# The Strassen quarter sums of the FFN weights are formed in another phase, and the convolution's running sums move from SBUF to PSUM

**Trace summary.** One profiled execution on the slowest core, in us unless ns is written; L12 is line 12 of the kernel. 1 busy time (PEld: TensorE's weight loads), 2 busy tenths in 40 slices (PEclk: granted clock), 3 DMA queues, 4 the chain that ended last, 5 costly groups with the idle time before them and its releaser, 6 DMA issues. The chain is left out here.

```text
span 3324.7 us, 47134 instructions
## 1 busy us (share of the span) xinstructions
PE 3098.3 (93%) x15816; PEld 2657.1 (80%) x15816; DVE 1927.8 (58%) x2831; ACT 1385.6 (42%) x2631; POOL 611.5 (18%) x587
## 2 busy tenths in 40 slices
PE   7999999995999788879969999999999998999999
PEld 6877877774889656658858888899999997888887
DVE  3346456463667547954455555766676664455655
ACT  3334334343778446832233322433343333334443
POOL 5353535321111056822210000000000000000000
PEclk9999999997999898989989999999999999999999
DMA  8675959577666132356764444655575555666875
GB/s 276 233 280 217 336 192 334 186 262 152 136 143 125 40 91 73 88 184 206 222 219 149 144 152 142 220 174 173 176 242 167 176 173 208 237 214 229 282 249 209
DMA packets 499889, 640.87 MB, mean 193 GB/s; under 512 B 174512, under 2 KB 299872, under 8 KB 495328
## 3 DMA queue, kind: packets, MB, share of 16 engines
q1 hardware_dynamic: 473280, 533.21, 51.1%
q0 software_dynamic: 23600, 100.80, 8.5%
q10 hardware_dynamic: 2880, 5.24, 0.4%
HBM read 461.93 MB, written 177.75 MB: 192 GB/s over the span
## 5 line engine op out<-in xcount | busy, mean ns | idle before, releaser
L65 PE MATMUL u_acc<-u_h_hi,u_w_hi 128*128 128x384 f32 (+1 forms) x1848 | 653.0, 353 | 23.9 <-DVE u_h_lo L2382 19.9
L66 PE MATMUL u_acc<-u_h_lo,u_w_hi 128*128 128x384 f32 (+1 forms) x1848 | 652.6, 353 | 0.0
L67 PE MATMUL u_acc<-u_h_hi,u_w_lo 128*128 128x384 f32 (+1 forms) x1848 | 652.6, 353 | 0.0
L65 PEld LDWEIGHTS u_acc<-u_h_hi,u_w_hi 128*128 128x128 f32 x1848 | 347.8, 188 | 49.6 <-DVE u_w_lo L2370 24.7
L66 PEld LDWEIGHTS u_acc<-u_h_lo,u_w_hi 128*128 128x128 f32 x1848 | 347.7, 188 | 24.4
L67 PEld LDWEIGHTS u_acc<-u_h_hi,u_w_lo 128*128 128x128 f32 x1848 | 347.7, 188 | 24.2
L2626 ACT CAST d_hi<-d_raw 128x896 fp32r<-128x896 f32 (+1 forms) x231 | 224.3, 980 | 282.0 <-DMA d_raw<-hid_ops 150.7
L460 DVE TENSOR_TENSOR i_w_lo<-i_raw,i_w_hi 128x2048 fp32r<-128x2048 f32 x60 | 151.1, 2518 | 303.0 <-ACT i_w_hi L332 303.0
L65 PE MATMUL d_acc<-d_hi 128*128 128x512 f32 x770 | 300.7, 391 | 16.9 <-DVE d_lo L2647 12.7
L2647 DVE TENSOR_TENSOR d_lo<-d_raw,d_hi 128x896 fp32r<-128x896 f32 (+1 forms) x231 | 252.0, 1132 | 109.1 <-ACT d_hi L2626 103.6
L66 PE MATMUL d_acc<-d_lo,d_hi 128*128 128x512 f32 x770 | 300.3, 390 | 0.0
(11 more groups left out here) (262 smaller groups left out, 5815.4 us busy)
## 6 DMA issues: line engine op xcount, KB each, us to landing
u_w_lo<-w_ops SPq DMA_DIRECT2D x264, 256.0 KB, 3.0
i_raw<-w_in_dram SPq DMA_DIRECT2D x60, 1024.0 KB, 6.9
u_w_raw<-w_ffn_dram SPq DMA_DIRECT2D x198, 256.0 KB, 3.1
d_raw<-wd_ops SPq DMA_DIRECT2D x132, 256.0 KB, 5.6
d_raw<-hid_ops SPq DMA_DIRECT2D x154, 192.0 KB, 6.1
d_raw<-w_down_dram SPq DMA_DIRECT2D x99, 256.0 KB, 5.7
i_ops<-w_ffn_dram POOLq DMA_DIRECT2D x44, 512.0 KB, 6.2
w_ops<-i_ops POOLq DMA_DIRECT2D x22, 1024.0 KB, 6.0
```

The source lines that it names most:

```text
L65: pe.matmul(out, w_hi, x_hi, start=first, stop=False, skip_group_check=resumed)
L66: pe.matmul(out, w_hi, x_lo, start=False, stop=False, skip_group_check=resumed)
L67: return pe.matmul(out, w_lo, x_hi, start=False, stop=last, skip_group_check=resumed)
```

**Old kernel.**

- Time, median of 3 runs (lowest to highest): 3319.32 us (3314.33 to 3326.24)
- The profiled execution's own time: 3326.84 us
- Its span: 3324.7 us
- Busy in the span: PE / DVE / ACT / POOL: 3098.3 / 1927.8 / 1385.6 / 611.5 us
- Mean granted TensorE clock: 0.965
- DMA packets: 640.87 MB, mean 193 GB/s

**Task.**

```python
h = rmsnorm(x, norm1_w)
proj = h @ w_in                                   # q, k, v, z, xBC, dt
q, k, v, z, xBC, dt_f, dt_b = jnp.split(proj, splits, axis=-1)
att = neighbourhood_attention(rms(q), rms(k), v, rpb)      # 8 heads of 64, window 8 x 16
xBC = jax.nn.silu(depthwise_conv(xBC, conv_w, conv_b))     # 5 taps, centred, 1,024 channels
ssm = ssd_mixer(z, xBC, ...)
x = x + jnp.concatenate([att, ssm], axis=-1) @ w_out
h2 = rmsnorm(x, norm2_w)
return x + (jax.nn.silu(h2 @ w_gate) * (h2 @ w_up)) @ w_down   # D_FF 2,816
```

**Patch.** In the projection phase GpSimd now makes only the 11 sets of the down weights, 3, 2, 2, 2 and 2 a block. The 22 sets of gate and up weights are made in the attention phase: three for each of the seven heads prepared ahead, after the copies of bands 0, 1 and 2, and one at the end. Both now overwrite the loaded quarters, load a set in one DMA, and issue the next load after two of the four sums. The order of the sums in DRAM changes, and the FFN's tables with it.

The convolution's running sum of the first two tiles of a step is in PSUM (`ps_conv`, and `ps_dt` after the dt projection has been copied out); only a third tile, in the last block, uses SBUF.

```diff
-        cy = sb("cy", [P, CB, TB])
+        cy = sb("cy", [P, TB])
+        ps_conv = ctx.enter_context(nc.psum_tensor("i_ps_conv", [P, TB], F32))
...
-        ops = sb("ops", [P, 2, 8, TB])
+        ops = sb("ops", [P, 2, 4, TB])
...
+        def conv_home(place):
+            return (ps_conv, ps_dt, cy)[place]
+        def tile_before(tb, s, place):
+            for before in range(s - 1, 3, -1):
+                if len(convs(tb, before, True)) > place:
+                    return convs(tb, before, True)[place]
+            return None if place == 2 else (tb - 2, KX - 2 + place)
...
+            def tap0(now, s, place):
+                (tb, j), before = convs(now, s, True)[place], tile_before(now, s, place)
                 b, n = j % CB, tb * (KX // CB) + j // CB
                 act.wait_ge(cx_loaded[b], 16 * (n + 1))
-                act.wait_ge(co_ready[b], n)
-                act.activation(cy[:, b], cx[:, b, 0:TB], ACT.Identity, scale=par_cols[:, j, 2:3],
+                if before:
+                    act.wait_ge(co_ready[before[1] % CB], before[0] * (KX // CB) + before[1] // CB + 1)
+                if place == 1:
+                    act.wait_ge(dt_ev_ready, now + 1)
+                act.activation(conv_home(place)[:], cx[:, b, 0:TB], ACT.Identity, scale=par_cols[:, j, 2:3],
...
-                        dve.scalar_tensor_tensor(cy[:, b], cx[:, b, t:t + TB], par_cols[:, j, 2 + t:3 + t], cy[:, b],
+                        dve.scalar_tensor_tensor(y, cx[:, b, t:t + TB], par_cols[:, j, 2 + t:3 + t], y,
...
             def token_block(tb, more, conv):
-                for n in range(OPS * tb, min(OPS * (tb + 1), 3 * FP)):
-                    if n + 1 < 3 * FP:
-                        load_ops(n + 1)
-                    make_ops(n)
+                for n in range(sum(SETS[:tb]), sum(SETS[:tb + 1])):
+                    make_set(n)
...
                         pe.wait_ge(dt_ev_ready, tb)
+                        if not isinstance(tb, int) or tb > 1:
+                            pe.wait_ge(co_ready[(KX - 1) % CB], (tb - 1) * (KX // CB))
... attention_phase
+        ops = sb("ops", [P, 2, 4, TB])
...
+            def load_set(n):
+                wait(pool, ops_stored[n % 2], 16 * (n // 2))
+                pool.dma_start(ops[:, n % 2].rearrange("p q c -> p (q c)"), w_up[n]).then_inc(ops_loaded[n % 2], 16)
+            def make_set(n):
+                buf = n % 2
+                pool.wait_ge(ops_loaded[buf], 16 * (n // 2 + 1))
+                a21, a11, a12, a22 = (ops[:, buf, q] for q in range(4))
+                pool.tensor_tensor(a22, a21, a22, ALU.add).then_inc(ops_made, 1)
+                pool.wait_ge(ops_made, 4 * n + 1)
+                pool.tensor_tensor(a21, a11, a21, ALU.subtract).then_inc(ops_made, 1)
+                if n + 1 < SETS:
+                    load_set(n + 1)
+                pool.wait_ge(ops_made, 4 * n + 2)
+                pool.tensor_tensor(a11, a22, a11, ALU.subtract).then_inc(ops_made, 1)
+                pool.wait_ge(ops_made, 4 * n + 3)
+                pool.tensor_tensor(a12, a12, a11, ALU.subtract).then_inc(ops_made, 1)
+                pool.wait_ge(ops_made, 4 * n + 4)
+                pool.dma_start(w_up_ops[n], ops[:, buf]).then_inc(ops_stored[buf], 16)
+            def head_sets(n, head):
+                for g in range(BANDS):
+                    twin_q_high(head, g)
+                    if g < 3:
+                        make_set(n + g)
...
-            pairs(pool, pair)
+            load_set(0)
+            for h in range(1, HEADS):
+                head_sets(3 * (h - 1), (h // 2, h % 2))
+            for n in range(3 * (HEADS - 1), SETS):
+                make_set(n)
... ffn_up_phase
-    SUM = {1: 1, 2: 2, 3: 0, 6: 3}
+    SUM = {1: 1, 2: 0, 3: 3, 6: 2}
... ffn_down_phase
-    SUM = {1: 1, 3: 2, 4: 0, 5: 3}
+    SUM = {1: 3, 3: 1, 4: 0, 5: 2}
```

More of the change, by code:

```diff
@@ L67, in split_products, with in_proj_phase @@
     return pe.matmul(out, w_lo, x_hi, start=False, stop=last, skip_group_check=resumed)
-def in_proj_phase(nc, x, w_in, cols, qk_w, bias_pad, copies, ident_dram, w_ffn, w_down, q_s, k_s, v_s, z_s, dtT, xbcT, xcT,
-                  w_ops, wd_ops):
+def in_proj_phase(nc, x, w_in, cols, qk_w, bias_pad, copies, ident_dram, w_down, q_s, k_s, v_s, z_s, dtT, xbcT, xcT, wd_ops):
     SLOTS = 12
@@ L92, in in_proj_phase @@
     LAST_CONVS = (3, 3, 2, 2, 3, 1, 2, 0)
-    OPS = 7
+    SETS = (3, 2, 2, 2, 2)
     with ExitStack() as ctx:
@@ L363, in h_high, with conv_silu @@
                 act.copy(h_hi[:, :, tok], h_f[:, :, tok]).then_inc(h_hi_done, 1)
-            def tap0(tb, j):
+            def tap0(now, s, place):
+                (tb, j), before = convs(now, s, True)[place], tile_before(now, s, place)
                 b, n = j % CB, tb * (KX // CB) + j // CB
                 act.wait_ge(cx_loaded[b], 16 * (n + 1))
-                act.wait_ge(co_ready[b], n)
-                act.activation(cy[:, b], cx[:, b, 0:TB], ACT.Identity, scale=par_cols[:, j, 2:3],
+                if before:
[3 more added lines that the diff above has]
+                act.activation(conv_home(place)[:], cx[:, b, 0:TB], ACT.Identity, scale=par_cols[:, j, 2:3],
                                bias=par_cols[:, j, 1:2]).then_inc(tap0_done[b], 1)
-            def conv_silu(tb, j):
+            def conv_silu(tb, j, place):
                 b, n = j % CB, tb * (KX // CB) + j // CB
@@ L376, in conv_silu @@
                 act.wait_ge(co_stored[b], 16 * n)
-                act.activation(co[:, b], cy[:, b], ACT.Silu).then_inc(co_ready[b], 1)
+                act.activation(co[:, b], conv_home(place)[:], ACT.Silu).then_inc(co_ready[b], 1)
             def squares(tb, s, u):
@@ L409, in token_block @@
                     if s > 0:
[L410 to L413, removed]
+                        for place, tile in enumerate(convs(tb, s - 1, conv)):
+                            conv_silu(*tile, place)
+                    for place in range(len(convs(tb, s, conv))):
+                        tap0(tb, s, place)
                     if s == 5:
@@ L485, in taps @@
                 for t in range(1, D_CONV):
-                    for tb, j in tiles:
+                    for place, (tb, j) in enumerate(tiles):
+                        y = conv_home(place)[:]
                         b, n = j % CB, tb * (KX // CB) + j // CB
@@ L571, in h_low @@
                     .then_inc(h_lo_done, 1)
[L573 to L586, removed]
@@ L588, in load_ops @@
-            def load_ops(n):
+            w_halves = w_down.rearrange("(h k p) c -> k p h c", h=2, p=P)
+            def load_set(n):
                 if n >= 2:
                     pool.wait_ge(ops_stored[n % 2], 16 * (n // 2))
[L592 to L597, removed]
-                buf = n % 2
[L600 to L617, removed]
@@ new lines, in load_set @@
+                pool.dma_start(ops[:, n % 2].rearrange("p (h l) c -> p h (l c)", h=2), w_halves[n]) \
+                    .then_inc(ops_loaded[n % 2], 16)
+            def make_set(n):
+                buf = n % 2
+                b11, b12, b21, b22 = (ops[:, buf, q] for q in range(4))
+                pool.wait_ge(ops_loaded[buf], 16 * (n // 2 + 1))
+                pool.tensor_tensor(b11, b12, b11, ALU.subtract).then_inc(ops_made, 1)
+                pool.wait_ge(ops_made, 4 * n + 1)
+                pool.tensor_tensor(b12, b22, b12, ALU.subtract).then_inc(ops_made, 1)
+                if n + 1 < FP:
+                    load_set(n + 1)
+                pool.wait_ge(ops_made, 4 * n + 2)
+                pool.tensor_tensor(b22, b22, b11, ALU.subtract).then_inc(ops_made, 1)
+                pool.wait_ge(ops_made, 4 * n + 3)
+                pool.tensor_tensor(b21, b21, b22, ALU.subtract).then_inc(ops_made, 1)
@@ L618, in make_ops @@
                 pool.wait_ge(ops_made, 4 * n + 4)
-                dst = w_ops[n // 2, n % 2] if n < 2 * FP else wd_ops[n - 2 * FP]
-                pool.dma_start(dst, ops[:, buf, 4:8]).then_inc(ops_stored[buf], 16)
+                pool.dma_start(wd_ops[n], ops[:, buf]).then_inc(ops_stored[buf], 16)
             def token_block(tb, more, conv):
-                for n in range(OPS * tb, min(OPS * (tb + 1), 3 * FP)):
-                    if n + 1 < 3 * FP:
-                        load_ops(n + 1)
-                    make_ops(n)
+                for n in range(sum(SETS[:tb]), sum(SETS[:tb + 1])):
+                    make_set(n)
@@ L645, in _ @@
             pool.wait_ge(consts_made, 2)
-            load_ops(0)
+            load_set(0)
             for tb in range(NTB):
@@ L649, in _ @@
             pool.wait_ge(bias_copied, 16 * 16)
-            pool.wait_ge(ops_stored[0], 16 * 17)
-            pool.wait_ge(ops_stored[1], 16 * 16)
+            pool.wait_ge(ops_stored[0], 16 * (FP // 2 + 1))
+            pool.wait_ge(ops_stored[1], 16 * (FP // 2))
         @block.tensor
@@ L730, in __init__, with attention_phase @@
         self.dt_loaded = sem("dt_loaded")
```

(38 more changed lines are left out.)

**Effect.** Slower: a run takes 1.6% more time than it did.

The changed kernel takes 3370.27 us (median of 4 runs, 3366.99 to 3381.06) against 3320.7 us (4 runs, 3314.33 to 3326.24) of the kernel before on the same chip: 1.0156 times, 95% interval 1.0126 to 1.0185. It is about 50 us slower, outside the predicted range of 3285 to 3350 us.

What follows compares the result with a forecast made beforehand. The prediction took TensorE to bound both the projection and the attention. From 3319 us it subtracted 16 us gained in the projection and added 10 us for late loads and query copies: 3313 us, range 3285 to 3350.

Steps and rivals of the forecast that it cites:

- The projection gains 16 us: Projection: TensorE's 12.6 us of waits for value evictions vanish, the 18.6 us for low parts mostly stay; about 16 us gained.
- VectorE and GpSimd hold each other up when both work in SBUF: Projection: convolution taps mostly take 741 ns but up to 4612, while GpSimd's sums stretch from 1313 to as much as 4595.
- VectorE does not suffer in the attention: Attention: VectorE's small operations never exceed 155 ns although GpSimd works beside them, so added sums should not slow it.
- GpSimd has the room: Attention: 22 sets of four 1.3 us sums make 115 us, against 13.43 us of GpSimd work per 100 us.
- The transfers cost 10 us with the late copies included: Attention: 22 sets, 46 MB, take 129 us of DMA; most should hide, leaving 10 us for late loads and query copies.
- The way to the other side: Attention: query copies queue behind sums awaiting loads; TensorE stalls 42 us in all, giving 3345 us; slower by over 0.3%: 0.32.
- The clock: A steadier clock was to give a few us, counted within the projection's gain of about 16 us.

**Why the prediction was wrong.**

The prediction set a gain of 16 us in the projection against a loss of 10 us in the attention and forecast 3313 us (range 3285 to 3350). The kernel took 3370 us, 1.0156 times the kernel before (1.0126 to 1.0185).

The main cause of the slowdown: the attention phase grew from 340.7 to 403.8 us, because GpSimd does its work in program order, and the copies of the next head's queries, which TensorE needs at the start of that head, were put behind the sets of sums and the sets' own DMA waits: TensorE waited 46.4 us for them, some at each of seven heads. With the three sets of a head moved behind the copies of bands 0, 2 and 4, instead of 0, 1 and 2, the same bytes and sums took 363.5 us and the whole kernel 1.0027 times the kernel before: 40 of the 63 us went with the order. The second cause is the sets' 46 MB against the heads' own loads; 22 loads and 22 stores of 1 MB, added to the attention of a kernel that makes no sums there, lengthened it by 32 us. In four profiles that had such transfers and next to no late copies the attention was 23 to 41 us longer than before, so 22 to 40 of the 63 us are the late copies' part.

Step by step:

- *The projection gains 16 us.* Right in size: 787.2 to 771.2 us, with TensorE's waits for the value evictions down from 12.6 to 0.2 us and the 18.6 us for the low parts unchanged, as forecast. But it had been put to both parts together. Moving the sets away gave all of it with the taps still in SBUF (768.7 us); PSUM with the sets in place gave 4 to 13 us.
- *VectorE and GpSimd hold each other up when both work in SBUF.* The runs bear it out: with all the sums beside them, the convolution's taps took up to 4612 ns in SBUF and at most 760 ns in PSUM; with two thirds of the sums moved away, SBUF taps took at most 754 ns. The Trainium skill, "SBUF — State Buffer", section "SBUF: two separate sides", says that VectorE and GpSimd share a pair of ports, which an operation holds to its end, among others a VectorE operation with two inputs in SBUF beside a GpSimd operation that reads SBUF; these times agree.
- *VectorE does not suffer in the attention.* Right: with the 88 sums added there, and no transfers, the attention took 341.2 us against 340.9.
- *GpSimd has the room: 115 us of sums, and only 13 us of work in 100 us.* This is the step that failed. Over the phase it was true (181 us of 404 busy), but the room was needed inside a head. In the kernel before, the first of a head's five copies starts 26 to 30 us before TensorE begins that head, so all five must be done within some 28 us. In the changed kernel they took from 873.86 to 909.55 us at one head, 35.7 us. Five copies of 1.05 us and three sets with 5.1 us of sums make 20.6 us, which fits. The transfers' issues (0.59 and 0.58 us a set) and the waits for loads and stores inside the sets (26.9 and 36.8 us over 22 sets, 2.9 us a set) add 12 us, and these 33 us do not fit. With the sums alone no copy was late, and with the sums left out of the changed kernel, the transfers staying in their places, TensorE waited 1.1 us for copies: it took both.
- *The transfers cost 10 us with the late copies included.* Mis-sized. That term measured 63 us, late copies, contention and the clock together. The prediction had 129 us of transfers against 86 us of free DMA time in the 200 us it looked at; over the whole phase 119 us were free (340.7 us at a mean share of 0.65). That packets overlap and heads load ahead was taken to hide the difference; it did not: where the copies were in time, TensorE waited 7 to 21 us for keys, a wait not on its list before, and where the first load was issued at the phase's start, VectorE waited 13 to 14 us for the first bias, against 10.3 before.
- *The way to the other side: late copies, 6 us at each of seven heads, 3345 us.* This was what happened, 41.3 us at six heads and 5.1 us at the seventh, against the 42 us named. It had been put outside the likeliest case, and with nothing added to it for contention or the clock. The trace before had a warning: in the projection GpSimd waited 117.0 us at 19 of the sets for the store of an earlier one, some 6 us each.
- *The clock.* The prediction put nothing on it in the attention. It fell there from 0.91 to 0.84: in the changed kernel 1.00 was granted from 880 to 900 and from 920 to 940 us, but 0.74 from 900 to 920 us, where TensorE had stood idle for 6.14 us. The same 2,256 products took 304.4 us instead of 290.6. With TensorE kept busy by products that nobody uses while it waited, the clock was 0.89 and the attention 398.0 instead of 403.8 us: about 6 us, by one profile. The larger part of the 63 us was idle time, 49.3 us.

What stays open: the single profiles with the transfers and next to no late copies spread over 19 us (363.5 to 382.1 us), and moving the sets also moves the transfers, so late copies and contention cannot be told apart more closely than that. How much of the contention is the load and how much the store was not tried.

A version faster than both kernels is the convolution's part alone, 0.9948 times the kernel before (0.9926 to 0.9971), with the sets where they were.

**What to carry to other kernels.**

Whether an engine has room is asked between one deadline and the next, not over a phase: list what stands ahead of the urgent instruction in its engine's program, with the DMA waits inside it, and compare that with the time until somebody needs the result. Fill-in work goes behind the last urgent item of a round, not between them. Moving transfers from one phase to another is costed by the DMA share that the target phase already has, and a mean of 0.65 does not mean that a third is free where it is needed (in stretches of 20 us of the kernel before, the attention's share lay between 0.04 and 1.23); an estimate of demand over free time that exceeds one should be booked, not argued away.

**What the runs showed of the hardware that had not been expected.**

- Transfers cost time though the mean DMA share of the phase stays under one: with 44 transfers of 1 MB on GpSimd's queue the attention's mean share rose from 0.65 to 0.96, and the phase lost 32 us. The Trainium skill, "DMA: Bandwidth & Descriptors", section "Issuing engines are not separate DMA queues", says that transfers of all issuing engines run on the same 16 DMA engines and interleave; the runs agree, for the keys, which SyncE loads, kept TensorE waiting 15.4 us beside GpSimd's transfers.
- The step from the attention to the scan is 3.8 us longer when GpSimd's transfers ran in the attention: VectorE's first instruction of the scan waited 7.4 us there, against 3.6 us before. It was 7.4 us with the transfers alone and 3.7 us with the sums alone, so it goes with the transfers; by what means was not tried.
- Two remedies for the same wait do not add: the projection took 768.7 us with fewer sums, 772.9 to 781.8 us with PSUM, and 767.2 to 774.2 us with both.
